# An expert's first extra pass, set in pieces between the normal products of its pair

**Profile.** One profiled execution on the slowest core, in us unless ns is written; L12 is line 12 of the kernel. 1 busy time (PEld: TensorE's weight loads), 2 busy tenths in 40 slices (PEclk: granted clock), 3 DMA queues, 4 the chain that ended last, 5 costly groups with the idle time before them and its releaser, 6 DMA issues.

```text
span 1817.1 us, 24689 instructions
## 1 busy us (share of the span) xinstructions
PE 1684.1 (93%) x9282; PEld 881.7 (49%) x9282; DVE 664.6 (37%) x1414; ACT 452.8 (25%) x896; POOL 163.2 (9%) x128
## 2 busy tenths in 40 slices
PE   8998989999898888899999998899989998899996
PEld 7867643333586443333344544333358767433332
DVE  3444563122316553232312216222244444552223
ACT  2674312111214111111211102111123934111111
POOL 1014110000300100000020100000030131100000
PEclk9999989999999899999999998999999999899998
DMA  9621189999952588689964529799994420599995
GB/s 333 254 117 49 71 333 419 422 421 424 380 203 100 205 342 335 253 359 421 404 248 168 220 93 396 308 423 421 423 376 160 159 94 25 232 395 420 423 421 243
DMA packets 107165, 521.90 MB, mean 287 GB/s; under 512 B 10819, under 2 KB 19060, under 8 KB 65788
## 3 DMA queue, kind: packets, MB, share of 16 engines
q1 hardware_dynamic: 93680, 497.05, 68.3%
q10 hardware_dynamic: 11020, 14.07, 2.3%
q0 software_dynamic: 2304, 8.39, 1.2%
HBM read 510.03 MB, written 9.45 MB: 286 GB/s over the span
## 4 chain that ended last, share of the span: by engine, by line
PE 80%; DVE 8%; DMA 6%; issue 2%; ACT 2%; SPq 1%; DVEq 0%; ACTq 0%; POOL 0%
PE bank L2228 21%; PE bank L1856 12%; PE bank L1864 9%; PE bank L2274 8%; DMA ring<-in_e_w 5%; PE bank L2308 5%; PE bank L1891 5%; PE bank L2182 3%; PE bank L1978 2%; SPq L565 1%; PE bank L2107 1%; PE bank L2215 1%; DVE work L1688 1%; PE bank L2238 1%; PE bank L2319 1%
## 5 line engine op out<-in xcount | busy, mean ns | idle before, releaser
L2228 PE MATMUL bank<-ring,work 128*64 128x512 f32 x1152 | 257.2, 594 | 10.0 <-DMA ring<-in_e_w 7.3
L1688 DVE TENSOR_TENSOR work<-bank,work 64x512 f32<-64x512 f32 x64 | 68.2, 1066 | 505.3 <-ACT work L1062 505.1
L1856 PE MATMUL bank<-HT,ring 128*128 128x256 f32 x1024 | 228.6, 382 | 0.0
L2274 PE MATMUL bank<-ring,work 128*64 128x512 f32 x896 | 207.3, 598 | 13.7 <-DMA ring<-in_e_w 5.5
L1856 PEld LDWEIGHTS bank<-HT,ring 128*128 128x128 f32 x1024 | 195.7, 192 | 36.1 <-issue 10.4
L1864 PE MATMUL bank<-ring,HT 128*128 128x512 f32 x384 | 167.3, 594 | 0.0
L2228 PEld LDWEIGHTS bank<-ring,work 128*64 128x64 f32 x1152 | 82.1, 137 | 167.9 <-issue 153.5
L1062 ACT ACTIVATE work<-bank 64x512 f32<-64x512 f32 x64 | 37.6, 588 | 424.2 <-PE bank L2228 424.2
L2308 PE MATMUL bank<-work 128*128 128x512 f32 x256 | 119.6, 611 | 5.4 <-DVE H L1711 5.4
L2274 PEld LDWEIGHTS bank<-ring,work 128*64 128x64 f32 x896 | 60.2, 136 | 125.1 <-issue 108.1
L2228 PE MATMUL bank<-work 128*64 128x512 f32 x384 | 115.8, 595 | 0.0
(11 more groups left out here) (336 smaller groups left out, 1845.7 us busy)
## 6 DMA issues: line engine op xcount, KB each, us to landing
ring<-in_e_w SPq DMA_DIRECT2D x144, 1024.0 KB, 14.6
ring<-in_e_w SPq DMA_DIRECT2D x56, 2048.0 KB, 18.0
early_slot<-in_e_w SPq DMA_DIRECT2D x48, 1024.0 KB, 14.2
work<-in_e_w SPq DMA_DIRECT2D x48, 1024.0 KB, 13.6
ring<-in_a_w_in SPq DMA_DIRECT2D x15, 2048.0 KB, 19.7
HT<-in_e_w SPq DMA_DIRECT2D x16, 1024.0 KB, 17.5
work<-in_e_w SPq DMA_DIRECT2D x8, 2048.0 KB, 12.4
ring<-in_c_w_in SPq DMA_DIRECT2D x8, 2048.0 KB, 25.7
```

Of the source, the lines that this page charges most:

```text
L1688: v.tensor_tensor(by_m(h_[j]), bank[b][CAP:, :], sil[j][CAP:, :], ALU.mult).then_inc(drained[b], 1)
L1856: ins = mm(dst[:, 0:SEQ], wt[:, k, n * P:(n + 1) * P], HT[:, k, :], start=k == 0, stop=k == KC - 1)
L2228: ins = mm(bank[b][lo:lo + CAP, :], x[:, k, :], wt[k], start=k == 0, stop=k == KC - 1, skip_group_check=True)
L2274: ins = mm(bank[b][nh * CAP:(nh + 1) * CAP, :], h[:, m, :], w2[m][:, nh * 512:(nh + 1) * 512], start=m == 0, stop=m == 3, skip_group_check ...
```

**Starting point.**

| what | us |
|---|---|
| median of three runs (lowest, highest) | 1820.02 (1817.93, 1821.96) |
| time of the profiled execution | 1819.07 |
| its span in the trace | 1817.1 |
| TensorE (PE) busy | 1684.1 (93%) |
| VectorE (DVE) busy | 664.6 (37%) |
| ScalarE (ACT) busy | 452.8 (25%) |
| mean granted TensorE clock, of 1 | 0.971 |

**Computes.**

```python
def grouped_moe(h, w_router, router_bias, w1, w3, w2):      # run in each of the 4 layers
    scores = sigmoid(t @ w_router)                          # 256 tokens, 16 experts in 4 groups of 4
    ...                                                     # best group, top 2 of its experts, normalised gates
    for e in range(16):
        h = silu(t @ w1[e]) * (t @ w3[e])                   # 1024 -> 512
        out = out + gates[:, e:e+1] * (h @ w2[e])           # 512 -> 1024

for i in range(4):                                          # mixer: DeltaNet, attention, gMLP, DeltaNet
    h = layer_norm(DN_ALPHA * h + mixer_i(h), ...)
    h = layer_norm(DN_ALPHA * h + grouped_moe(h, ...), ...)
```

**Patch.** For the 28 pairs that are not the first of a layer, the first extra pass of an expert no longer stands as one block behind its up product. It uses banks 0 and 1 and is cut in pieces. For the first expert of a pair, `narrow_up` follows its up product, then comes the scatter of the pair before, then the rest of the pass. For the second expert, `narrow_up` follows its up product, `narrow_turn` stands between the halves of the first expert's down product, `narrow_down` behind that product, and the pass's scatter at the end of the pair. Each piece stands in an `If` of its own. Passes from the second on run in a separate loop (`rare_pass`), inside an `If` for more than 96 tokens on TensorE. VectorE's additions of the scatter of the pair before (`scattered`) move from the start of the second expert's work to the end of the first one's. Lead pairs keep the old form.

```diff
+                    def last_piece():
+
+                        b0 = act.snap(steps_done)
+                        act.wait_ge(baton, b0 + 7)
+                        a(m_y, bank[0][:, :], ACT.Copy).then_inc(baton, 1)
+                        act.reg_add(steps_done, steps_done, PASS_STEPS)
+
...
+                            else:
+                                with act.Fori(2, PASSES) as n:
+                                    with act.If(counted[j] > n * Q + Q):
+                                        b0 = act.snap(steps_done)
+                                        act.wait_ge(baton, b0 + 2)
+                                        a(m_sil[CAP:CAP + Q, :], bank[0][0:Q, :], ACT.Silu).then_inc(baton, 1)
+                                        act.wait_ge(baton, b0 + 5)
+                                        a(m_turned[:, 0:SEQ + P], bank[1][:, 0:SEQ + P], ACT.Copy).then_inc(baton, 1)
+                                        act.wait_ge(baton, b0 + 7)
+                                        a(m_y, bank[0][:, :], ACT.Copy).then_inc(baton, 1)
+                                        act.reg_add(steps_done, steps_done, PASS_STEPS)
+                                b0 = act.snap(steps_done)
+                                act.wait_ge(baton, b0 + 2)
+                                a(m_sil[CAP:, 0:SEQ], bank[0][0:CAP, 0:SEQ], ACT.Silu).then_inc(baton, 1)
+                                act.wait_ge(baton, b0 + 5)
+                                a(m_turned[:, 0:SEQ + P], bank[1][:, 0:SEQ + P], ACT.Copy).then_inc(baton, 1)
+                                if j == 0:
+                                    last_piece()
...
+                        if j and not lead:
+                            with act.If(counted[1] > CAP):
+                                last_piece()
...
+                    def add_pass(b0):
+
+                        dve.wait_ge(h_ready, 2 * nres)
+                        dve.wait_ge(baton, b0 + 9)
+                        for b in range(4, 8):
+                            ins = v.tensor_tensor(part(b), bank[b][:, :], part(b), ALU.add)
+                        ins.then_inc(baton, 1)
+                        dve.reg_add(steps_done, steps_done, PASS_STEPS)
+
...
-                        if not lead:
-                            scattered(it - 1)
...
+                        if not lead:
+                            with dve.If(counted[j] > CAP):
+                                b0 = dve.snap(steps_done)
+                                dve.wait_ge(baton, b0 + 3)
+                                v.tensor_tensor(by_m(m_h[:, 0:SEQ]), bank[0][CAP:, 0:SEQ], m_sil[CAP:, 0:SEQ], ALU.mult).then_inc(baton, 1)
+                                if j:
+                                    add_pass(b0)
+                            if j == 0:
+                                scattered(it - 1)
+                                with dve.If(counted[j] > CAP):
+                                    add_pass(dve.snap(steps_done))
+                            continue
...
+                def narrow_scatter(it):
+
+                    b0 = pe.snap(steps_done)
+                    for b in range(4, 8):
+                        pe.wait_ge(drained[b], it + first[b])
+                    pe.wait_ge(baton, b0 + 8)
+                    for tt in range(TT):
+                        for nh in range(2):
+                            rr = slice(nh * CAP, (nh + 1) * CAP)
+                            ins = mm(bank[4 + 2 * tt + nh][:, :], m_turned[rr, tt * P:(tt + 1) * P], m_y[rr, :], start=True, stop=True)
+                    ins.then_inc(baton, 1)
+                    pe.reg_add(steps_done, steps_done, PASS_STEPS)
...
+                        if not lead:
+                            with pe.If(counted[j] > CAP):
+                                with pe.If(counted[j] > CAP + Q):
+                                    w2 = weights(4 + j)
+                                    with pe.Fori(2, PASSES) as n:
+                                        with pe.If(counted[j] > n * Q + Q):
+                                            rare_pass(it, j, w1, w3, w2)
+                                b0 = pe.snap(steps_done)
+                                pe.wait_ge(baton, b0 + 1)
+                                narrow_up(0, m_x, w1, w3).then_inc(baton, 1)
+                            if j == 0:
+                                scatter(it - 1, lambda b, n: free(2, 1))
+                                with pe.If(counted[0] > CAP):
+                                    b0 = pe.snap(steps_done)
+                                    pe.wait_ge(baton, b0 + 4)
+                                    narrow_turn(1).then_inc(baton, 1)
+                                    pe.wait_ge(baton, b0 + 6)
+                                    w2 = weights(4)
+                                    narrow_down(0, w2).then_inc(baton, 1)
+                                    narrow_scatter(it)
+                                turn(2, h_[0])[1].then_inc(filled[2], 1)
+                            continue
...
-                        if j == 0 and not lead:
-                            scatter(it - 1, lambda b, n: free(2, 1))
-                            turn(2, h_[0])[1].then_inc(filled[2], 1)
...
                             head = down(2, hT[0], w2, (0, 1))[0]
+                            if not lead:
+                                head.then_inc(weights_read, 1)
+                                with pe.If(counted[1] > CAP):
+                                    b0 = pe.snap(steps_done)
+                                    pe.wait_ge(baton, b0 + 4)
+                                    narrow_turn(1).then_inc(baton, 1)
                             free(3, 1)
                             turn(3, h_[1])[1].then_inc(filled[3], 1)
                             tail = down(2, hT[0], w2, (2, 3))[1]
-                        if not lead:
+                        if j and not lead:
                             head.then_inc(weights_read, 1)
                         tail.then_inc(filled[2 + j], 1)
+                        if j == 0 and not lead:
+                            with pe.If(counted[1] > CAP):
+                                w2 = weights(5)
+                                b0 = pe.snap(steps_done)
+                                pe.wait_ge(baton, b0 + 6)
+                                narrow_down(0, w2).then_inc(baton, 1)
+                    if not lead:
+                        with pe.If(counted[1] > CAP):
+                            narrow_scatter(it)
 
                 for it in range(E // 2):
                     pair(it, it == 0)
```

More of the change, by code:

```diff
@@ L1063, in pair @@
                         with act.If(counted[j] > CAP):
[L1064 to L1073, removed]
+                            if lead:
+                                with act.Fori(1, PASSES) as n:
+                                    with act.If(counted[j] > n * Q + Q):
+                                        b0 = act.snap(steps_done)
+                                        act.wait_ge(baton, b0 + (more + 2))
+                                        a(m_sil[CAP:, 0:SEQ], bank[5][0:CAP, 0:SEQ], ACT.Silu).then_inc(baton, 1)
+                                        act.wait_ge(baton, b0 + (more + 5))
+                                        a(m_turned[:, 0:SEQ + P], bank[6][:, 0:SEQ + P], ACT.Copy).then_inc(baton, 1)
+                                        act.wait_ge(baton, b0 + (more + 7))
+                                        a(m_y, bank[7][:, :], ACT.Copy).then_inc(baton, 1)
+                                        act.reg_add(steps_done, steps_done, PASS_STEPS + more)
+                            else:
+                                with act.Fori(2, PASSES) as n:
+                                    with act.If(counted[j] > n * Q + Q):
+                                        b0 = act.snap(steps_done)
[6 more added lines that the diff above has]
+                                        act.reg_add(steps_done, steps_done, PASS_STEPS)
+                                b0 = act.snap(steps_done)
+                                act.wait_ge(baton, b0 + 2)
[4 more added lines that the diff above has]
+                                    last_piece()
@@ L1633, in scattered @@
                 def scattered(s):
+                    steps = dve.snap(steps_done)
+                    dve.wait_ge(baton, steps)
                     for b in range(4, 8):
@@ L1663, in move_x, with rare_passes @@
                         v.tensor_copy(x_[:, :, CAP * j:CAP * (j + 1)], xc[:, :, bass.ds(start, CAP)]).then_inc(x_moved, 1)
+                    def rare_passes(j):
+                        with dve.Fori(2, PASSES) as n:
+                            with dve.If(counted[j] > n * Q + Q):
+                                over_sel(it, j, n)
+                                b0 = dve.snap(steps_done)
+                                dve.wait_ge(baton, b0 + 3)
```

(42 more changed lines are left out.)

**After the run.** Run time went down by 0.53%.

| | before | after |
|---|---|---|
| median of 20 runs (lowest, highest), us | 1822.53 (1817.93, 1829.31) | 1812.37 (1808.11, 1819.11) |
| ratio after to before, 95% interval | | 0.9947 (0.9934 to 0.996) |
| profiled execution: time, span, us | 1819.07, 1817.1 | 1811.04, 1809.1 |
| TensorE busy, us | 1684.1 | 1683.9 |
| instruction queue (q8), packets | 131 | 160 |

The account below looks back on a forecast made before the run. TensorE sets the expert stage's pace, standing still only around extra passes. Of 19.8 us of waits 17.2 us go; about 1.5 us of clock is set against 1.5 us for new Ifs: 1803 us, between 1796 and 1814.

Parts of the forecast that it names:

- The waits of the extra passes: TensorE's waits in four extra passes of the expert stage: 19.8 us together, of which 17.2 us would go.
- the scatter of the pair before (twice): Scatter of the pair before, in the extra passes: TensorE waited 5.4 us (twice) for the additions to H.
- The clock: Stretch right behind one pass: its stalls left the granted clock at 0.70, counted as about 1.5 us of 5.60 us.
- untaken Ifs as nearly free: New Ifs on TensorE: about 1.5 us charged, as the down product behind an untaken If started after 0.42 us.
- The rival that the prediction named: Four new Ifs in each of 28 pairs not hidden: about 0.4 us each, 43 us, 1846 us; slower had chance 0.10.
- Transfers: Weights in the expert stage: all released no later than before, so their transfers should follow; no size given.

**Why the prediction was only half right.**

- **The waits of the extra passes: right in sum.** The prediction summed TensorE's waits in the four passes, 19.8 us, and let 17.2 us go. They went from 19.8 to 3.9 us, so 15.9 us went. What it missed is 1.3 us: where both experts of a pair have a pass, the second one's narrow up product now waits until VectorE has copied the selected tokens.
- **One cause in that sum was misread.** The prediction laid 5.4 us, the scatter of the pair before (twice), to VectorE's additions. TensorE's sequencer was then still in the five empty turns of the pass loop: in one of the two cases it left them at 775.24 us, the additions ended at 775.39 us, and the product started at 775.61 us (the other is alike). Moving the additions alone would not have freed this time; the change also took the loop out of the way. An empty turn took 0.77 us there, not the 0.4 us that the prediction got from dividing a visible wait of 2.3 us by six turns; the rest was hidden behind the last products.
- **The clock: right in kind, too small.** It counted 1.5 us for the low clock left by the stalls of one pass. In the pair with two passes the mean granted clock was 0.94 before and 1.00 after, and TensorE's busy time for the same products fell from 45.82 to 42.25 us, 3.6 us. The three pairs with passes together became shorter by 19.8 us, a little more than the 18.7 us that waits and clock had in the forecast before the Ifs were charged.
- **The step that failed: untaken Ifs as nearly free.** The prediction saw no gap behind an untaken If and set 1.5 us against all new ones. No gap did not mean no cost: before the change 16 branches of TensorE's sequencer took 1.5 to 2.9 us each, waiting for code, and queued products hid them all. The change also puts the passes from the second on, which never run on this data, into the Ifs behind the up products, and TensorE now jumps over 66 products there in place of 54. After it 39 branches wait, for up to 6.1 us, and the queued products no longer cover the longest. The profile after has nine stops, 12.5 us, in pairs without a pass, each ending 2.5 to 2.8 us after a transfer on the instruction queue began; that queue carried 160 packets in place of 131.
- **The main cause, shown.** With that never-run code alone taken out of the changed kernel, and the new order and its Ifs kept (it then leaves out passes from the second on), the time was 1800.37 us (0.987 of the kernel before), the packets 130, and one stop of 1.8 us was left. So the new order is worth about 23 us, and 12 us of that were given back to the fetching of code that never runs. With the same code put into the kernel before, the time rose by 43 us, from 1823.65 to 1866.53 us. Taking code out also shifts what follows, but in three layouts that keep it the stops were 9.6 to 14.3 us.
- **The stops cost clock too.** TensorE's busy time was 1684.1 us before, 1683.9 us after and 1679.7 us without the never-run code. The scatter behind the longest stop took 5.37 us at a mean granted clock of 0.72, and 3.70 us without that code; the compaction behind the wait of 5.7 us took 5.72 us in place of 3.68 us.
- **The rival that the prediction named** was the number of Ifs, at 0.4 us each, 1846 us. It is not that: with the new Ifs in place and the code gone, they cost nothing that shows.
- **Transfers.** The prediction let the weights follow without a price or a gain. TensorE's waits for weights were 12.8 us before (7.3 and 5.5), 4.8 us after and 8.9 us without the never-run code. About 4 us of the 23 us came from there: the end of the gMLP layer's experts no longer waits. In the changed kernel the weights also caught up while TensorE stood still.
- **Where luck came in.** In the profiled executions the waits of the passes (15.9 us), the clock of their pairs (3.6) and the weights (8.0) gave 27.5 us; the stops (12.7), the compaction (2.8) and the clock elsewhere (3.4) took 18.9 us. The rest, 8.6 us, fits a span that is 8.0 us shorter. The 8.0 us from the weights and 2 us of clock were in no term of the forecast and made good about half of what was lost; that the total came out as near to the forecast as it did is luck.
- **What sets the size of the cost is open in part.** Not the amount of code alone: with as many packets the cost was 12 us in the change and 43 us in the kernel before. Not the length of the jump alone: with the never-run code in Ifs of its own, and jumps of at most 42 products, the time was 1822.35 us, 10 us worse than the change. The place does count: 16 or 32 never-run products at the start of the program, which shift all the rest, gave 1808.02 and 1818.33 us, with the stops behind other Ifs. Which rule of the fetching links place and jump was not settled.
- **Not isolated:** the wait ahead of the compaction (the transposes of the chosen rows in a lead pair), 5.7 us in the profile after. It ends when the last copy of the chosen rows has landed, at 1597.30 us, 0.09 us before the product. Without the never-run code such waits were 3.2 us in all, before the change 2.9 us; why the rows came later against TensorE's work was not tried.

The Trainium skill, "Runtime: NRT & Kernel Launch", section "Instruction fetch mechanics", states that instructions are fetched in blocks of 16 KiB, in sequence, and that a taken branch to a page outside the window makes the engine wait for the fetch of that page. The traces agree: 160 packets made 2.62 MB, 16.4 KB each, and the long branches end 2.4 to 2.6 us after such a transfer began. How wide the window is, no run here shows.

**What to carry to other kernels.**

Code in a branch that never runs is not free on the engine that sets the pace: it is fetched too, and each jump over it can outrun the fetching. A jump that shows no gap may only be hidden behind queued products. After such a change compare the packets of the instruction queue and look for waits marked "issue", or laid to an engine that the program does not wait for there, in stages that the change did not mean to touch. Keep rare cases out of unrolled code where that can be done (a form that keeps these passes but stands in the program only once was not tried), and take a difference of half a per cent between two layouts of the same work as what the layout alone can make (1808.02 and 1818.33 us here).

**What the runs showed of the hardware that was not expected.**

- Never-run code raised the packets of the instruction queue from 130 to 160, about one more for each of the 28 pairs.
- Such a packet took about 1.1 us (1.07 us for the one at 325.44 us), but TensorE's sequencer went on only some 2.5 us after it began, and the stopped product 2.4 to 2.9 us after it began.
- A taken branch on TensorE lasted 0.2 to 0.5 us where the code was there, and up to 6.1 us in the changed kernel where it was not. Up to 4.2 us of that left no gap between the products.
- Moving all code by 16 or 32 never-run products, with nothing else changed, gave 1808.02 and 1818.33 us, around the 1812.37 us of the changed kernel.
